# One subtraction of the first stage moved from VectorE to GpSimd in a transformer-like trunk

### Which function is being tuned?

```python
def rms_norm(x, g):
    xf = x.astype(jnp.float32)
    y = xf * lax.rsqrt(jnp.mean(xf * xf, axis=-1, keepdims=True) + EPS)
    return (y * g.astype(jnp.float32)).astype(x.dtype)

def swiglu(x, wg, wu, wd):
    return (jax.nn.silu(x @ wg) * (x @ wu)) @ wd

x = x + 0.5 * swiglu(rms_norm(x, n_f1), wg1, wu1, wd1)
...
```

### Which lines change?

The difference of the two halves of x for the fourth product is formed by GpSimd, in one operation, in place of VectorE. GpSimd waits for all nine tiles of x to be copied into their place, and for the first five squares. VectorE's wait for the squares and its operation are gone from its sequence.

```diff
@@ gpsimd
             pool.affine_select(out=ident[:], in_=ident[:], compare_op=ALU.not_equal, fill=1.0, base=0,
                                pattern=[[-1, P]], channel_multiplier=1).then_inc(ones_set, 1)
 
+            wait_copied(pool, NTILE + 1)
+            pool.wait_ge(x_sq, KP + 1)
+            pool.tensor_tensor(x_op_raw(0, 3)[:], x_block(1, 2), x_block(1, 1), ALU.subtract).then_inc(t1_raw, 1)
+
             pool.wait_ge(r_full, 2)
@@ vector
             for m in range(KP):
                 t3_sum(0, m)
                 t2_sum(0, m)
-            dve.wait_ge(x_sq, KP + 1)
-            t1_sum(0, 0, KP)
             first_copy(1, 6, 1, 2)
             w_op_lo(1, 0)
             w_op_lo(1, 1)
```

### What does the profiler show before the change?

The page is one execution under the profiler, slowest core; times in us unless marked ns, Lnnn a source line. Parts: engine busy times, 40 slices in busy tenths (PEclk is TensorE's granted clock), DMA queues, the critical chain, the costliest instruction groups (busy, mean ns, idle before and its releaser), DMA issues.

```text
span 1935.7 us, 36589 instructions
## 1 busy us (share of the span) xinstructions
PE 1923.0 (99%) x14844; PEld 1906.3 (98%) x14844; DVE 1301.3 (67%) x1872; ACT 758.3 (39%) x1076; POOL 78.7 (4%) x63
## 2 busy tenths in 40 slices
PE   9999999999999999999999999999999999999998
PEld 8999999999999999999999999999999999999998
DVE  6966767667886884244446597676676696868634
ACT  7533333334342454121164363333333352434624
POOL 0000000000000002000040100000000000000121
PEclk9999999999999999999999999999999999999999
DMA  6232232325551532111132032323223354541202
GB/s 201 83 105 82 87 136 85 104 82 203 187 201 39 167 117 75 44 34 33 33 129 66 23 111 94 133 83 104 82 82 116 110 201 171 180 151 55 88 23 90
DMA packets 142703, 202.87 MB, mean 105 GB/s; under 512 B 5752, under 2 KB 116048, under 8 KB 139152
## 3 DMA queue, kind: packets, MB, share of 16 engines
q1 hardware_dynamic: 142608, 201.51, 30.8%
HBM read 146.58 MB, written 54.91 MB: 104 GB/s over the span
## 4 chain that ended last, share of the span: by engine, by line
PE 91%; DVE 6%; ACT 1%; issue 1%; DMA 0%; DVEq 0%; POOL 0%; ACTq 0%; SPq 0%; POOLq 0%
PE ps L2788 65%; PE ps L2712 21%; DVE wr_lo L1740 1%; DVE xl L2495 1%; PE ps L2854 1%; PE ps L3080 0%; PE ps L3100 0%; PE ps L2942 0%; PE ps L2976 0%; PE ps L3106 0%; PE ps L2737 0%; DVE acc L1719 0%; PE ps L3040 0%; DVE x L2005 0%; DVE op_lo L1772 0%
## 5 line engine op out<-in xcount | busy, mean ns | idle before, releaser
L2788 PE MATMUL ps<-op_hi,wr_hi 128*128 128x264 f32 x3640 | 740.3, 284 | 3.3 <-DVE sr L1865 1.8
L2788 PE MATMUL ps<-op_hi,wr_lo 128*128 128x264 f32 x3640 | 742.5, 285 | 0.0
L2788 PE MATMUL ps<-op_lo,wr_hi 128*128 128x264 f32 x3640 | 741.1, 285 | 0.0
L2788 PEld LDWEIGHTS ps<-op_hi,wr_hi 128*128 128x128 f32 x3640 | 567.3, 189 | 4.7 <-issue 2.4
L2788 PEld LDWEIGHTS ps<-op_hi,wr_lo 128*128 128x128 f32 x3640 | 565.1, 189 | 0.0
L2788 PEld LDWEIGHTS ps<-op_lo,wr_hi 128*128 128x128 f32 x3640 | 563.9, 188 | 0.0
L1122 ACT ACTIVATE wr_hi<-wr_raw 128x512 fp32r<-128x512 f32 (+1 forms) x268 | 162.3, 618 | 361.0 <-DVE wr_raw L1750 137.4
L2712 PE MATMUL ps<-xh,wh 128*128 128x352 f32 x888 | 202.6, 329 | 0.7 <-DVE tg L2620 0.5
L2712 PE MATMUL ps<-xh,wl 128*128 128x352 f32 x888 | 195.8, 322 | 0.0
L1740 DVE TENSOR_TENSOR wr_lo<-wr_raw,wr_hi 128x512 fp32r<-128x512 f32 (+1 forms) x268 | 173.9, 671 | 22.6 <-ACT wr_hi L1122 17.0
L1122 ACT ACTIVATE wr_hi<-wpair 128x512 fp32r<-128x512 f32 (+1 forms) x201 | 122.7, 615 | 149.9 <-PE ps L2788 136.2
(11 more groups left out here) (320 smaller groups left out, 1686.8 us busy)
## 6 DMA issues: line engine op xcount, KB each, us to landing
h_ops<-hq SPq DMA_DIRECT2D x22, 1848.0 KB, 7.0
op_raw<-h_ops SPq DMA_DIRECT2D x28, 1056.0 KB, 8.6
wpair<-in_w_ffn_up SPq DMA_DIRECT2D x22, 1024.0 KB, 5.4
wpair<-in_w_ffn_gate SPq DMA_DIRECT2D x21, 1024.0 KB, 9.0
wpair<-in_w_ffn_down SPq DMA_DIRECT2D x16, 1024.0 KB, 8.8
wst<-in_w_in SPq DMA_DIRECT2D x22, 512.0 KB, 3.8
op_raw<-h_ops SPq DMA_DIRECT2D x14, 792.0 KB, 5.2
wpair<-in_w_ffn_down SPq DMA_DIRECT2D x8, 768.0 KB, 5.4
```

The source lines that it names most:

```text
L2788: last = pe.matmul(ps[:, out + h, 0:TQ], w_[idx][:, m, :], x_[:, n, h * TQ:h * TQ + TQ], start=idx in (0, 1, 3) and m == 0 and w_ is wr_hi ...
```

### How fast was the old version?

| what | value |
|---|---|
| time, median of 3 runs | 1937.65 us (1937.17 to 1938.21) |
| the profiled execution: time / span | 1937.45 us / 1935.7 us |
| busy, TensorE | 1923.0 us (99%) |
| busy, VectorE | 1301.3 us (67%) |
| busy, ScalarE | 758.3 us (39%) |
| busy, GpSimd | 78.7 us (4%) |
| share of the chain that ended last | TensorE 91%, VectorE 6%, ScalarE 1%, issue 1% |
| granted TensorE clock, all 40 slices of the span | 9 tenths or more of full speed |

### Faster or slower?

Change in run time: +0.16%.

| | before | after |
|---|---|---|
| time, median | 1937.5 us (1934.68 to 1938.4, 14 runs) | 1940.78 us (1937.35 to 1942.19, 14 runs) |
| the profiled execution: time / span | 1937.45 / 1935.7 us | 1941.76 / 1940.0 us |
| busy, VectorE | 1301.3 us | 1304.0 us |
| busy, GpSimd | 78.7 us | 83.6 us |
| busy, TensorE | 1923.0 us | 1925.4 us |

The ratio is 1.0016, with a 95% interval of 1.001 to 1.0023: the change made the kernel about 3 us slower. VectorE lost an operation of 2.35 us, and is busy 2.7 us longer. That is the first thing to follow.

A forecast was written before the change was run, and what follows sets the result against it. VectorE was taken to bound the kernel where the change acts (about 34 to 88 us), TensorE behind it. Of 2.35 us removed, 0.40 us is gained and 0.35 us arrives: 1937.65 - 0.35 = 1937.3 us, range 1936.0 to 1938.6 us.

The forecast's parts named there:

- within 0.2%: Whole kernel: time changes by less than 0.2% (3.9 us) either way, chance 0.94; faster 0.03, slower 0.03.
- What the change saves: VectorE loses a 2.35 us operation but waits for ScalarE's eighth square until 43.66 us, gaining 0.40 us against 44.06 us.
- What GpSimd takes: GpSimd's difference on 2112 columns: 4.9 to 6.7 us, there at 44.0 to 45.8 us; ScalarE reads just before 48.95 us.
- What the two engines do to each other: VectorE beside GpSimd's difference: might slow by 37%, as GpSimd's 3.37 us against 2.46 us; only a counter-case, no own chance.
- the case named against the forecast: Mutual slowing costs VectorE about 1.8 us over 6.7 us; sums 0.8 us late, end 0.4 us later: 1938.1 us.
- What followed on TensorE: TensorE waits shortly behind VectorE's sequence and again at 63 us, so most of the 0.40 us reaches the end.

### Why was the prediction wrong?

Forecast was 1937.3 us with a range of 1936.0 to 1938.6, "within 0.2%" at 0.94. Measured were 1940.78 us; with a ratio of 1.0016 (1.001 to 1.0023) it is within 0.2% by its median, but outside the range and on the slower side. In a second set, the same kernel took 1939.2 us beside 1936.82 us of the kernel before (ratio 1.0009, 0.9999 to 1.0018).

**What the change saves: right.** The forecast was that taking the 2.35 us operation from VectorE brings only about 0.35 to 0.40 us, as VectorE then waits for ScalarE's eighth square. With GpSimd writing zeros in place of reading, VectorE waited 1.51 us for just this square, and started its next sum 0.35 us earlier than before, counted from the same start. How much of this reaches the end is not shown: it is too small for the medians.

**What GpSimd takes: right in what it decided, a little high in size.** Forecast were 4.9 to 6.7 us for the difference; it took 4.76 us, and ScalarE, its reader, did not wait for it.

**What the two engines do to each other: wrong, and this is the step that failed.** I had read GpSimd's 3.37 us in place of 2.46 us for the same operation as a mutual slowing of 37%. The sum of the forecast had no term for it; only in the case named against the forecast was it priced, at 1.8 us on VectorE (6.7 - 6.7 / 1.37), 1.0 us of it hidden in idle time, and 0.4 us at the end. In fact one engine holds the other until its instruction is through. **The main cause of the slower time is this hold: the VectorE step that runs beside GpSimd's difference (the last of the eight sums formed just ahead of where VectorE used to form the difference itself) took 5.32 us in place of 0.77 us, 4.55 us lost for 2.26 us saved, on the chain that set the end.** With a write of GpSimd in place of its read, the step took 0.77 us and the kernel 1936.88 us beside 1936.82 us of the kernel before. With the difference formed on both engines, so that the hold was there without the saving, TensorE came back 4.55 us later than in the kernel before, counted from the same start, and the kernel took 1943.07 us (of these executions at least the profiled one had TensorE's slower pace as well, see below). With the difference cut in four, the same step was held 1.13 us, about the length of a piece (1.19 us), and the operations behind it were held in turn.

This had stood in the trace of before. VectorE's low half of a weight (128x1024) has a median of 1.22 us over 25 rows and a longest of 3.49 us. The long row and one of the usual length read (VectorE, then GpSimd, of the kernel before):

```profile
1003.06 3.49 DVE L1692 TENSOR_TENSOR wl<-wst,wh 128x1024 fp32r<-128x1024 f32 x1
...
1822.34 1.22 DVE L1692 TENSOR_TENSOR wl<-wst,wh 128x1024 fp32r<-128x1024 f32 x1
```

```profile
1002.09 3.38 POOL L1020 TENSOR_TENSOR mix<-mix,r_gate 128x1056 f32<-128x1056 f32 x1 [2.02 <-DVE mix L2480]
...
1822.50 3.37 POOL L1034 TENSOR_TENSOR x<-x,h 128x1056 f32<-128x1056 f32 x1 [716.27 <-DVE h L2627]
```

GpSimd's operation ends at 1005.47 us and VectorE's at 1006.55 us, 1.08 us behind: it had waited for the rest of the other, on data that the two don't have in common. The 3.37 us against 2.46 us are the reverse case: GpSimd's operation at 1822.50 us began 0.16 us behind VectorE's, which ended at 1823.56 us, and was held for the 1.06 us between; that covers the 0.91 us by which it is longer. The other rows of 3.37 us are like it: the one at 1892.52 us, too, began 0.16 us behind a VectorE row of 1.22 us, while VectorE was idle beside the one of 2.46 us. Which one is held is decided by who starts first, and how long by the other's instruction, not by a share. Here VectorE started 0.01 us behind an instruction of 4.76 us.

The Trainium skill, "SBUF — State Buffer", section "Who interferes with whom" and, for the last point, section "SBUF: two separate sides", states the rule: a VectorE instruction with two inputs in SBUF contends with a GpSimd instruction that reads SBUF, but not with one that only writes it, and the one that comes second blocks for the whole instruction. The runs here agree: the step took 5.32 us beside the read, and ended only 0.57 us behind GpSimd's instruction; it took 0.77 us beside the write; and the copy out of PSUM, which has no input in SBUF, took 0.70 us between held neighbours.

**What followed on TensorE: missing in the forecast.** VectorE's lateness made TensorE wait 2.34 us in place of 0.45 us ahead of its third product of the second unit, and it came back at half clock, so that this product's 24 matmuls took 4.67 us in place of 3.16 us. The kernel before has a fall of the clock too in its profiled execution, behind 88.65 us, so this 1.5 us cancels between the two profiles; with the difference in four pieces TensorE waited 2.06 us and came back at full clock, and had the fall later, as the kernel before. So it can be a part of the median, but no run here says how large.

**How much of the median is the hold.** The net of hold and saving is 2.29 us. The medians differ by 3.3 us in the first set and by 2.4 us in the second, and the shortest times by 2.7 us (1937.35 against 1934.68) and 2.4 us (1936.95 against 1934.59). The two profiled executions differ by 4.3 us, because the one after has TensorE's slower pace in the first block and the one before the faster: 2.5 us. The same changed kernel showed the faster pace in another execution, and was then 1.5 us behind. So the pace moves single executions by more than the change does; that the change also makes the slower pace more frequent is neither shown nor excluded. With the difference formed on both engines, even the shortest of the five runs (1942.6 us) had the slower pace.

**The range** was narrow beside the spread of single runs: the three known ahead lay between 1937.17 and 1938.21 us, but 26 runs of the kernel before spread from 1934.59 to 1940.04 us, and its medians of 14 and of 26 runs differ by 0.7 us. That alone would not have carried the median to 1940.78 us.

### What carries over to other kernels?

Before moving a two-input operation from VectorE to an idle GpSimd, ask what VectorE does in that time: if its instructions have both inputs in SBUF and GpSimd's operation starts first, it can cost VectorE nearly its whole length, here 4.55 us lost beside an operation of 4.76 us to save one of 2.35 us. By these runs there is no such price where VectorE copies out of PSUM or where GpSimd only writes; where VectorE waits anyway there is nothing to hold, but no run here places the operation there. In the trace of the kernel at hand, look for VectorE rows whose largest duration stands out from the median of their line, and lay GpSimd's timeline beside them: a held instruction is booked as busy, so no list of waits shows it.

### What did the runs show of the hardware that I had not expected?

- A hold ends with the holder's instruction: VectorE's 0.77 us step took 5.32 us beside one of 4.76 us, and 1.90 us beside a piece of a quarter of it. The engines alternate between instructions, and both pay: GpSimd's four pieces took 6.58 us together.
- TensorE, never waiting and at a granted clock of 1.00, has two paces in the same loop: 1646 or 1647 matmuls in 200 us (121.5 ns each; the kernel before, the changed kernel once, the kernel in which GpSimd writes zeros) or 1636 or 1637 (122.2 ns; the kernels with both differences and with four pieces, and the changed kernel once). A pace holds from 100 us to 465 us in each of these executions, and the changed kernel shows either. What sets it stays open.
- Waits of much the same length did or did not bring the clock down: it fell behind 1.77 us at 88.65 us in the kernel before, and behind 1.77 us at 89.86 us in the one with four pieces; behind 1.78 us at 91.98 us in the changed kernel and 1.77 us at 87.91 us in the one in which GpSimd writes zeros it stayed at 1.00. What decides it stays open.
